# The first block's norm factor is moved behind its products, with x and weights rounded plane by plane, in an eight-core streaming encoder layer

## The chip, the cores and the metric

The kernel runs as one program on the 8 NeuronCores of one Trainium2 chip. The metric is the device time of the slowest core in microseconds, lower is better. TensorE (PE) multiplies, VectorE (DVE), ScalarE (ACT) and GpSimd (POOL) work element by element, SyncE (SP) issues the transfers. Each engine has its own instruction stream in program order, and the streams meet only through semaphores.

## The reference

One layer of a chunk-causal encoder, for 2048 prompt frames and 32 sample frames of width 1024:

```python
h = rmsnorm(x, norm1_g)              # x * rsqrt(mean(x*x) + 1e-6) * g
proj = h @ w_in                      # q, k, v | RWKV-7 features | gates
xs = pf + (prev - pf) * mu           # token shift of the RWKV features
# decay, iclr and gate from small lora products of xs; delta-rule scan; group norm
x = x + merged @ w_out               # merged = sum of sigmoid(gate) * branch
x = x + (silu(h2 @ w_gate) * (h2 @ w_up)) @ w_down
```

The norm factor of a frame is one number for all features. It can multiply `x` ahead of the product with `w_in` or the product behind it.

## The kernel before

Each core owns 256 prompt frames and computes the RWKV state of all frames before them itself, from a prefix of 1792 frames in 7 blocks of 256 (with 4 frames of halo, `XB` = 260). Features lie on partitions, and x has `KD` = 8 planes of 128 features. Block b loads `xr` (one transfer of 1040 KB), normalises it and multiplies it with nine weight planes (`PRE_PLANES`), which stay in SBUF. Every fp32 operand of a large product is split in two parts of type fp32r, a rounded one (`hh`, `pw_hi`) and the rest (`hl`, `pw_lo`). A product is then 8 times three matmuls (hi hi, hi lo, lo hi, L805) into one PSUM bank. ScalarE reads the bank scaled by 1 - mu into `rw` (L1141), and VectorE adds the frame before times mu (`lerp`, L1513), which frees the bank. Products of blocks use two banks in turn, so the product two tiles later waits for this lerp.

The norm of a block: ScalarE squares x (L1112), VectorE adds the eight planes in three steps (L1500), TensorE multiplies with ones (tile `("ms", b)`, L747), VectorE copies the sum to `rs` (L1527), ScalarE takes log and exp (L1119, L1121; the log table may need a load at L1077), VectorE scales the eight planes (`xr`, L1489), and then in two halves ScalarE rounds (`hh`, L1129) and VectorE forms the rest (`hl`, L1510). Block 0's product waits for the first `hl`. The load of the next block's x waits on SP for both (`n_lo`, L636), as it overwrites `xr`.

The weight planes `pw_raw` are loaded at the start (L613), rounded on ScalarE (`pw_hi`, L1090), and their rest overwrites the raw plane (`pw_lo`, L1478, VectorE).

Beside the products runs the scan: pairs of 64-frame chunks pass through the streams `elementwise` (L861 is its lora product and L867 the head sums; they need tanh of plane 0, L1183), `inverse` (packed 32x32 products, L828) and `chain`. The order on each engine is written out by hand. Every stream yields a tag, and `run` (L168) emits the instructions of all streams of an engine by tag; of equal tags the stream named first goes first. `TP` = 44 tag units are a pair and `HOP` = 4. A tag is no time: it only fixes the order. Functions that set tags around the change: `Plan` (L197) for tiles, `norm_tag` (L535) for the norm's parts, `x.end` for what reads a product. Block 0's planes have tags 21.6, 34.4, 43.2, 50.4, 58, 73.6, 82.4, 90.4 and 98.4, and their ends are 31.1, 39.9, 47.9, 55.9, 67.1, 79.9, 88.7, 95.9 and 103.5. Block 1's square is at 42.8, its adds at 54.4, its first `hl` at 102.4, its second `hh` at 105.8 and its second `hl` at 107.6. The first tanh table load and tanh are at 65, and L861 of pair 0 is at 67.2.

Of the kernel before, what the change touches and what calls it, by code (L numbers as in the profile page):

```python
# [18 lines left out]
HALO = 4  # L19
# [165 lines left out]
LATE = (0, 1, 6, 7, 3, 4)  # L185

# [10 lines left out]
class Plan:  # L197


    def __init__(self):  # L200
# [67 lines left out]
        first_late = min(i for i, x in enumerate(tiles) if x.tag >= self.t_b)  # L268
        for i, x in enumerate(tiles):

            late = x.tag >= self.t_b
            x.bank = LATE[(i - first_late) % len(LATE)] if late else i % 2
            x.before, last[x.bank] = last.get(x.bank), x
            for m, part in enumerate(x.parts):
# [4 lines left out]
            e = "A" if x.key[0] in ("G", "sc", "vt", "tr", "pv") or x.key in (("ms", "2"), ("ms", "3")) else "V"  # L279
            count[e] += 1  # L280
            self.freed[x.key] = e, count[e]
# [6 lines left out]
def hybrid_layer(nc, xpre, xfull, w, w_down, col, mats, masks, lora_in, kv_cache, st_in, shift_in,  # L288
                 y, st_p, st_s, shift, kv_own, kv_s):
    plan = Plan()  # L290
    with ExitStack() as ctx:
# [88 lines left out]
        picked = new("picked", [128, 4, NSC])  # L380
        mxs = new("mxs", [128, 3, 4])
# [35 lines left out]
        p_mid = sem("block_half_read")  # L417
        n_sq, n_add, n_ln, n_rs, n_h, n_hi, n_lo = (sem(n) for n in (
# [116 lines left out]
        def norm_tag(b, part):  # L535
# [3 lines left out]
            if b == 0:  # L539
                return {"ld": 0.1, "sq": 0.4, "add": 0.45, "ln": 0.55, "h": 0.6, "hi": 0.7, "lo": 0.75, "hi1": 0.76, "lo1": 0.77}[part]  # L540
# [64 lines left out]
        def _(sp):  # L605
            def start():
                yield 0.0
                sp.dma_start(cst[:], col).then_inc(cst_ld, 16)
                yield 0.15
                sp.dma_start(mat[:], mats).then_inc(mat_ld, 16)  # L610
                for i in range(PRE_PLANES):
                    yield 0.2 + 0.1 * i
                    sp.dma_start(pw_raw[:, i], w[i]).then_inc(pw_ld[i], 16)  # L613
                    if i == 2:
                        sp.dma_start(lora[:, 0], lora_in[:, 0]).then_inc(tab_ld, 16)
                        sp.dma_start(mask[:], masks).then_inc(tab_ld, 16)
# [5 lines left out]
            def inputs():  # L622
                for n, b in enumerate(NORMS):
                    yield norm_tag(b, "ld")
                    if b == "F":

                        sp.wait_ge(n_lo, 2 * n)
# [6 lines left out]
                    if n:  # L634

                        sp.wait_ge(n_lo, 2 * n)  # L636
# [60 lines left out]
        def _(pe):  # L697
# [30 lines left out]

            def product():
                for x in plan.tiles:  # L730
# [4 lines left out]
                    if kind == "ms":  # L735
# [5 lines left out]
                        else:  # L741
                            i = NORMS.index(which)
                            pe.wait_ge(n_add, 3 * (i + 1))
# [8 lines left out]
                    for m, part in enumerate(x.parts):  # L752
# [12 lines left out]
                        if kind == "P":  # L765
                            mv = hh, hl
                            if x.key[2] == 0:
                                pe.wait_ge(n_lo, 2 * x.key[1] + 1)
                        elif kind in ("A", "G"):
                            mv = hhf, hlf  # L770
                            c0 = F0 if n == XA else CH if n == MT else 0
                            if x.key == ("A", 0):
                                pe.wait_ge(n_lo, 2 * NBLK + 2)
# [14 lines left out]
                        for i, k in enumerate(ks):  # L788
                            if x.key == ("W", 0):
# [3 lines left out]
                            if i == 4 and len(ks) > 4:  # L793
                                yield x.mid + 2.8 * m
                                if kind == "P" and x.key[2] == 0:
                                    pe.wait_ge(n_lo, 2 * x.key[1] + 2)
# [272 lines left out]
            run(product(), elementwise(), inverse(), chain(), outputs())  # L1069

        @block.scalar
        def _(act):
# [29 lines left out]
            def norms():  # L1102
                for i, b in enumerate(NORMS):
                    x_, s_, h_, _, n = norm_bufs(b)
                    yield norm_tag(b, "sq")
                    act.wait_ge(x_ld, 16 * (i + 1))
# [6 lines left out]
                    if b == 0:  # L1113
                        log_table()
# [5 lines left out]
                    act.wait_ge(n_ln, i + 1)  # L1120
                    act.activation(r_[:, 0:n], r_[:, 0:n], ACT.Exp, scale=-0.5).then_inc(n_rs, 1)  # L1121
                    for m in range(2):
# [5 lines left out]
                        act.wait_ge(n_h, KD * i + 4 * m + 4)  # L1128
                        act.activation(h_[:, 4 * m:4 * m + 4], x_[:, 4 * m:4 * m + 4], ACT.Copy).then_inc(n_hi, 1)  # L1129

            def dense_out():
                for x in plan.tiles:
                    kind, b, n = x.key[0], x.bank, x.n
                    if kind == "P":
                        _, blk, i = x.key
                        yield x.end
                        wait_done(act, *x.key)
# [3 lines left out]
                        act.activation(rw[blk % 2][:, i, :], PS[:, b, HALO:XB], ACT.Copy, scale=omu[:, i:i + 1]).then_inc(xs_a, 1)  # L1141
# [244 lines left out]

            act.wait_ge(ini, NINI)
# [85 lines left out]
        def _(dve):  # L1473
            def prefix_weights():
                for i in range(PRE_PLANES):
                    yield (0.5, 0.56, 0.85)[i] if i < 3 else 0.6 + 0.1 * i
# [14 lines left out]
            def norms():  # L1491
                for i, b in enumerate(NORMS):
                    x_, s_, h_, l_, n = norm_bufs(b)
                    r_ = rsf if b == "F" else rs
                    yield norm_tag(b, "add")
                    dve.wait_ge(n_sq, i + 1)
                    for m, half_ in enumerate((4, 2, 1)):
                        if m:
                            dve.wait_ge(n_add, 3 * i + m)
# [6 lines left out]
                    for m in range(2):  # L1506
                        yield norm_tag(b, ("lo", "lo1")[m])
                        dve.wait_ge(n_hi, 2 * i + m + 1)
# [7 lines left out]
            def dense_out():  # L1516
                n_xs = 0
                for x in plan.tiles:
                    kind, b, n = x.key[0], x.bank, x.n
                    if kind == "ms" and x.key[1] in NORMS:  # L1520
                        i = NORMS.index(x.key[1])
                        yield x.tag + (0.9 if x.key[1] else 0.02)
                        wait_done(dve, *x.key)
                        if i:

                            dve.wait_ge(n_h, KD * i)
# [478 lines left out]
```

## Time and profile before

| | us |
|---|---|
| median of 3 runs | 1039.88 |
| lowest and highest | 1039.52, 1056.31 |
| profiled execution | 1030.55 |
| its span, slowest of 8 cores | 1028.8 |
| spans of the cores | 1024.9 to 1028.8 |

A span runs from the first to the last instruction of a core. In a timeline a row has start, duration, engine, line, operation and tiles, and in brackets the idle time before it and what ended it. In the chain a row is one link: the work, wait or transfer that held up what came next.

### The profile page before, as it was taken

Reading aid. Unit: us, or ns where it says so; the run is one execution under the profiler, and the core shown is the slowest. Engines: PE = TensorE matmul, PEld = TensorE weight load, DVE = VectorE, ACT = ScalarE, POOL = GpSimd, SP = SyncE. Lnnn points to the kernel's source line nnn. Section 1 sums busy time; section 2 is a strip of 40 time slices with the busy share of each in tenths; the row PEclk is TensorE's granted clock in tenths of the full one; section 3 lists DMA queues with packets and bytes.
Section 4 is the critical chain, followed back from the end, with each engine's and each line's share of the span. In section 5 each row is a group of like instructions: output and inputs, shape, how many; then the busy total and the mean of one; then the engine's idle time right before and its main releaser. Section 6 shows DMA issues by size and latency. Waiting matters only on the chain.

```text
span 1028.8 us, 43716 instructions; the slowest of 8 cores (1024.9 to 1028.8 us)
## 1 busy us (share of the span) xinstructions
PE 937.1 (91%) x20101; PEld 859.1 (84%) x20101; DVE 619.3 (60%) x1128; ACT 540.2 (53%) x1018; POOL 256.7 (25%) x248
## 2 busy tenths in 40 slices
PE   1989999999998998988999988988899999999996
PEld 1878888888887887877879876877789899999996
DVE  5574657655664574475556655555457967777533
ACT  5654655566546555555546545554345655555441
POOL 0221131213121311321112221310000336555441
PEclk9999999999999999998989998999799999999998
DMA  8210101001001001012223322011125746556561
GB/s 263 52 44 3 45 4 44 6 4 46 3 4 46 3 11 54 4 47 64 85 67 101 104 59 65 25 68 44 44 75 174 251 141 193 186 182 181 174 184 57
DMA packets 30901, 82.47 MB, mean 80 GB/s; under 512 B 3584, under 2 KB 13696, under 8 KB 30592
## 3 DMA queue, kind: packets, MB, share of 16 engines
q1 hardware_dynamic: 30720, 79.70, 25.2%
q8 instruction: 158, 2.59, 1.0%
q14 instruction: 23, 0.19, 0.1%
HBM read 77.98 MB, written 1.80 MB: 78 GB/s over the span
## 4 chain that ended last, share of the span: by engine, by line
PE 69%; DVE 13%; ACT 10%; issue 5%; DMA 2%; POOL 0%; DVEq 0%; SPq 0%; ACTq 0%
PE PS L805 42%; PE PS L828 7%; ACT L1077 2%; PE PS L861 2%; DMA xr<-xpre 2%; PE PS L867 2%; ACT wh L1100 2%; PE PS L1022 1%; PE PS L839 1%; ACT ktl L1183 1%; DVE sq L1500 1%; PE PS L1014 1%; DVE xr L1489 1%; PE PS L1005 1%; PE PS L819 1%
## 5 line engine op out<-in xcount | busy, mean ns | idle before, releaser
L1100 ACT ACTIVATE wh<-raw 128x1024 fp32r<-128x1024 f32 (+1 forms) x120 | 125.2, 1044 | 123.2 <-PE PS L805 116.9
L805 PE MATMUL PS<-hh,pw_hi 128*128 128x260 f32 x504 | 159.2, 316 | 9.1 <-DVE hl L1510 6.1
L1486 DVE TENSOR_TENSOR wl<-raw,wh 128x1024 fp32r<-128x1024 f32 (+1 forms) x86 | 106.4, 1239 | 69.0 <-ACT wh L1100 68.2
L805 PE MATMUL PS<-hl,pw_hi 128*128 128x260 f32 x504 | 144.8, 287 | 1.0 <-issue 1.0
L805 PE MATMUL PS<-hh,pw_lo 128*128 128x260 f32 x504 | 144.6, 287 | 0.0
L828 PEld LDWEIGHTS PS<-pack,pack 32*32 32x32 f32 x8704 | 90.7, 107 | 40.5 <-issue 14.0
L828 PE MATMUL PS<-pack,pack 32*32 32x32 f32 x8704 | 105.5, 196 | 19.4 <-issue 6.1
L1448 POOL TENSOR_SCALAR tt<-pack,parity 128x256 f32<-128x256 f32 x34 | 33.1, 984 | 317.6 <-DVE pack L1714 317.6
L805 PEld LDWEIGHTS PS<-hh,pw_hi 128*128 128x128 f32 x504 | 97.2, 193 | 18.0 <-issue 9.7
L805 PE MATMUL PS<-h2h,wh 128*128 128x260 f32 x352 | 99.5, 283 | 2.2 <-DVE h2l L1629 2.2
L805 PEld LDWEIGHTS PS<-hl,pw_hi 128*128 128x128 f32 x504 | 97.2, 193 | 4.1 <-issue 4.0
L805 PE MATMUL PS<-h2l,wh 128*128 128x260 f32 x352 | 99.3, 282 | 0.0
L805 PE MATMUL PS<-h2h,wl 128*128 128x260 f32 x352 | 99.2, 282 | 0.0
L805 PE MATMUL PS<-hhf,wh 128*128 128x260 f32 (+2 forms) x288 | 96.0, 333 | 2.0 <-issue 2.0
L805 PEld LDWEIGHTS PS<-hh,pw_lo 128*128 128x128 f32 x504 | 97.4, 193 | 0.0
L1456 POOL TENSOR_TENSOR wl<-raw,wh 128x1024 fp32r<-128x1024 f32 (+1 forms) x34 | 79.4, 2334 | 57.5 <-ACT wh L1100 57.5
L1238 ACT ACTIVATE pack<-PS 128x256 f32<-128x256 f32 (+1 forms) x119 | 45.1, 379 | 82.7 <-PE PS L828 34.3
L805 PE MATMUL PS<-hlf,wh 128*128 128x260 f32 (+2 forms) x288 | 86.7, 301 | 0.0
L805 PE MATMUL PS<-hhf,wl 128*128 128x260 f32 (+2 forms) x288 | 86.6, 301 | 0.0
L1077 ACT ACT_TABLE_LOAD x43 | 55.2, 1283 | 33.6 <-DVE ktl L1661 28.4
L805 PEld LDWEIGHTS PS<-h2h,wh 128*128 128x128 f32 x352 | 66.1, 188 | 2.4 <-DVE h2l L1629 2.4
L1513 DVE SCALAR_TENSOR_TENSOR rw<-PS,cst,rw 128x256 f32<-128x256 f32 x63 | 30.3, 482 | 62.5 <-ACT rw L1141 62.2
(258 smaller groups left out, 2337.4 us busy)
## 6 DMA issues: line engine op xcount, KB each, us to landing
raw<-w SPq DMA_DIRECT2D x96, 512.0 KB, 3.9
raw<-w_down SPq DMA_DIRECT2D x16, 512.0 KB, 4.1
xr<-xpre SPq DMA_DIRECT2D x7, 1040.0 KB, 7.0
pw_raw<-w SPq DMA_DIRECT2D x9, 512.0 KB, 14.1
raw<-w_down SPq DMA_DIRECT2D x8, 384.0 KB, 3.9
xff<-xfull SPq DMA_DIRECT2D x1, 1424.0 KB, 6.1
xres<-xfull SPq DMA_DIRECT2D x1, 1040.0 KB, 9.0
y<-xres SPq DMA_DIRECT2D x8, 130.0 KB, 2.0
```

The lines of the kernel that those rows point to most:

```text
L805: mm = pe.matmul(PS[:, b, 0:n], wt, mov[:, kk_, c0:c0 + n], start=starts and a == 0, stop=stops and a == 2)
L819: mm = pe.matmul(PS[half(c), B_I[par ^ c], at0 + CH * j:at0 + CH * j + CH], lhs[half(par), j, cols], rhs_[half(par), j, cols], start=True, ...
L828: mm = pe.matmul(PS[quarter(q), b, 32 * h:32 * h + 32], lhs[quarter(q), h, :], rhs_[quarter(q), h, :], start=True, stop=True)
L861: mm = pe.matmul(PS[:, bk, PW * j:PW * j + PW], lora[rows, 0, 128 * j:128 * j + 128], x1s(p, 0, rows), start=True, stop=True)
L867: pe.matmul(PS[:, B_E, :], mat[:, M_HEAD], flat(nn[p % 2]), start=True, stop=True).then_inc(eT, 1)
L1077: act.preload_act_table_set(name)
L1100: act.activation(wh[i][:, 0:n], raw[raw_buf[u]][:, 0:n], ACT.Copy).then_inc(hi_done, 1)
L1238: act.activation(out, from_, ACT.Copy).then_inc(iA, 1)
L1448: pool.tensor_scalar(tt[p % 2][:, :, 32 * k:32 * k + 32], qd[:], parity[:, k:k + 1], None, ALU.mult).then_inc(iG, 1)
L1456: pool.tensor_tensor(wl[i][:, 0:n], raw[raw_buf[u]][:, 0:n], wh[i][:, 0:n], ALU.subtract).then_inc(lo_done["G"], 1)
L1486: dve.tensor_tensor(wl[i][:, 0:n], raw[raw_buf[u]][:, 0:n], wh[i][:, 0:n], ALU.subtract).then_inc(lo_done["V"], 1)
L1513: return dve.scalar_tensor_tensor(out=out, in0=prev, scalar=cst[:, C_MU + i:C_MU + i + 1], in1=out, op0=ALU.mult, op1=ALU.add)
```

## The change

For block 0 alone the products take x times the weight of the norm, and the factor `rs0` multiplies each product behind it (`rated`, on VectorE, for all 260 columns). ScalarE's `rw` and VectorE's lerp read `rated` instead of PSUM. x of block 0 comes in four transfers of two planes, `hh` and `hl` of it are made plane by plane, and TensorE waits for each plane. The square of it is in two halves, and POOL adds. The ones product moves behind the first plane's product into a bank of its own (5), and log reads it from PSUM. `pw_hi` and `pw_lo` get other tags. The `mats` transfer moves behind the second weight plane, and the first weight plane goes in front of most of x. TensorE begins with 20 fp32 matmuls on zeros, and ScalarE with the load of the log table. The load of block 1's x waits for block 0's planes and squares. Semaphore counts that the new waits shift are adapted (left out below).

```diff
+FIRST_SUM = 5
+WARM = 20
...
-            add(("ms", b), 0.5 if b == 0 else t0 - TP + (4.32 if b == 2 else 1.0) * HOP, XB, [None])
+            add(("ms", b), t0 + 3.0 * HOP if b == 0 else t0 - TP + (4.32 if b == 2 else 1.0) * HOP, XB, [None])
...
+        rated = [place(f"rated{i}", [128, XB], at_c + 2048 * n) for i, n in enumerate((11, 12))]
+        rs0 = place("rs0", [128, XB], at_c + 2048)
...
             if b == 0:
-                return {"ld": 0.1, "sq": 0.4, "add": 0.45, "ln": 0.55, "h": 0.6, "hi": 0.7, "lo": 0.75, "hi1": 0.76, "lo1": 0.77}[part]
+                return {"ld": 0.1, "hi": 0.4, "lo": 0.44, "sq": 0.5, "add": 0.55, "ln": plan.by["P", 0, 0].mid - 0.5}[part]
...
                 sp.dma_start(cst[:], col).then_inc(cst_ld, 16)
-                yield 0.15
-                sp.dma_start(mat[:], mats).then_inc(mat_ld, 16)
-                for i in range(PRE_PLANES):
+                for m in range(KD // 2):
+                    sp.dma_start(xr[:, 2 * m:2 * m + 2], xpre[:, 2 * m:2 * m + 2, 0:XB]).then_inc(x0_ld[m], 16)
+                    if m == 0:
+                        sp.dma_start(pw_raw[:, 0], w[0]).then_inc(pw_ld[0], 16)
+                for i in range(1, PRE_PLANES):
                     yield 0.2 + 0.1 * i
                     sp.dma_start(pw_raw[:, i], w[i]).then_inc(pw_ld[i], 16)
+                    if i == 1:
+                        sp.dma_start(mat[:], mats).then_inc(mat_ld, 16)
...
-                    if n:
-
-                        sp.wait_ge(n_lo, 2 * n)
+                    if n == 1:
+                        sp.wait_ge(x0_lo, KD)
+                        sp.wait_ge(n_sq, 2)
+                    else:
+
+                        sp.wait_ge(n_lo, 2 * n - 2)
                     sp.dma_start(xr[:], xpre[:, :, BT * b:BT * b + XB]).then_inc(x_ld, 16)
...
+            def warm():
+
+
+                yield 0.1
+                pe.wait_ge(ini, NINI)
+                for i in range(WARM):
+                    pe.matmul(PS[:, FIRST_SUM, 0:256], sts[0][:, 0:2].rearrange("p a w -> p (a w)"), flat(sts[0]), start=True, stop=True)
...
                         for i, k in enumerate(ks):
+                            if x.key == ("P", 0, 0):
+                                pe.wait_ge(x0_lo, k + 1)
...
             def prefix_weights():
                 for i in range(PRE_PLANES):
-                    yield (0.42, 0.5, 0.6)[i] if i < 3 else 0.5 + 0.1 * i
+                    yield (0.42, 0.6, 0.7, 0.8, 30.0, 33.0, 36.0, 39.0, 42.0)[i]
...
+                    if b == 0:
+                        for k in range(KD):
+                            yield norm_tag(b, "hi") + (0.01 * k if k < 3 else 0.02 + 0.01 * k)
+                            if k % 2 == 0:
+                                act.wait_ge(x0_ld[k // 2], 16)
+                            act.activation(hh[:, k], xr[:, k], ACT.Copy, scale=cst[:, C_N1 + k:C_N1 + k + 1]).then_inc(x0_hi, 1)
+                        yield norm_tag(b, "sq")
+                        for m in range(2):
+                            act.activation(sq[:, 4 * m:4 * m + 4], xr[:, 4 * m:4 * m + 4], ACT.Square).then_inc(n_sq, 1)
+                        yield norm_tag(b, "ln")
+                        wait_done(act, "ms", b)
+                        log_table()
+                        act.activation(rs0[:], PS[:, FIRST_SUM, 0:XB], ACT.Ln, bias=bias[:, 0:1], scale=1.0 / D).then_inc(evac["A"], 1)
+                        wait_freed(act, "ms", b)
+                        act.activation(rs0[:], rs0[:], ACT.Exp, scale=-0.5).then_inc(n_rs, 1)
+                        continue
...
                         yield x.end
-                        wait_done(act, *x.key)
+                        from_ = PS[:, b, HALO:XB]
+                        if blk:
+                            wait_done(act, *x.key)
+                        else:
+                            from_ = rated[i % 2][:, HALO:XB]
+                            act.wait_ge(x0_rated, i + 1)
...
+            log_table()
             act.wait_ge(ini, NINI)
...
+                yield norm_tag(0, "add")
+                for m in range(2):
+                    c0 = 4 * m
+                    pool.wait_ge(n_sq, m + 1)
+                    pool.tensor_tensor(sq[:, c0:c0 + 2], sq[:, c0:c0 + 2], sq[:, c0 + 2:c0 + 4], ALU.add).then_inc(n_add, 1)
+                    pool.wait_ge(n_add, 2 * m + 1)
+                    pool.tensor_tensor(sq[:, c0], sq[:, c0], sq[:, c0 + 1], ALU.add).then_inc(n_add, 1)
+                pool.wait_ge(n_add, 4)
+                pool.tensor_tensor(sq[:, 0], sq[:, 0], sq[:, 4], ALU.add).then_inc(n_add, 1)
...
             def prefix_weights():
                 for i in range(PRE_PLANES):
-                    yield (0.5, 0.56, 0.85)[i] if i < 3 else 0.6 + 0.1 * i
+                    yield (0.425, 0.61, 0.71, 0.81, 31.5, 34.0, 37.0, 40.0, 42.5)[i]
...
+                            dve.wait_ge(x0_hi, k + 1)
+                            dve.scalar_tensor_tensor(out=hl[:, k], in0=xr[:, k], scalar=cst[:, C_N1 + k:C_N1 + k + 1], in1=hh[:, k],
+                                                     op0=ALU.mult, op1=ALU.subtract).then_inc(x0_lo, 1)
...
                         _, blk, i = x.key
+                        from_ = PS[:, b, HALO - 1:XB - 1]
+                        if blk == 0:
+                            from_ = rated[i % 2][:, HALO - 1:XB - 1]
+                            yield x.end - 0.2
+                            wait_done(dve, *x.key)
+                            if i == 0:
+                                dve.wait_ge(n_rs, 1)
+                            if i >= 2:
+                                wait_freed(dve, "P", 0, i - 2)
+                            dve.tensor_tensor(rated[i % 2][:], PS[:, b, 0:XB], rs0[:], ALU.mult).then_inc(x0_rated, 1)
                         yield x.end + 0.4
                         n_xs += 1
                         dve.wait_ge(xs_a, n_xs)
-                        lerp(rw[blk % 2][:, i, :], PS[:, b, HALO - 1:XB - 1], i).then_inc(evac["V"], 1)
+                        lerp(rw[blk % 2][:, i, :], from_, i).then_inc(evac["V"], 1)
```

## Rows read from the trace of the kernel before

**Rows 1.** The page: span, chain that ended last, one costly group of POOL
```profile
span 1028.8 us, 43716 instructions; the slowest of 8 cores (1024.9 to 1028.8 us)
...
PE 69%; DVE 13%; ACT 10%; issue 5%; DMA 2%; POOL 0%; DVEq 0%; SPq 0%; ACTq 0%
...
L1456 POOL TENSOR_TENSOR wl<-raw,wh 128x1024 fp32r<-128x1024 f32 (+1 forms) x34 | 79.4, 2334 | 57.5 <-ACT wh L1100 57.5
```

**Rows 2.** The chain in order of time: start, duration, what
```profile
1.16 9.02 DMA xr<-xpre
...
22.11 2.38 DVE hl L1510 x2
...
32.91 8.90 PE PS L805 x72
41.80 1.12 PE PS L861 x16
...
60.58 1.24 DVE hl L1510
...
61.84 8.33 DMA xr<-xpre
```

**Rows 3.** The timeline of TensorE, ones product and the first products
```profile
16.08 1.23 PE L747 MATMUL PS<-sq,mat 128*128 128x260 f32 x2 [16.08 <-DVE sq L1500]
...
23.41 0.56 PE L805 MATMUL PS<-hh,pw_hi 128*128 128x260 f32 x1 [6.10 <-DVE hl L1510]
...
23.98 0.42 PE L805 MATMUL PS<-hh,pw_lo 128*128 128x260 f32 x1
24.20 0.42 PE L805 MATMUL PS<-hh,pw_hi 128*128 128x260 f32 x1
...
28.91 0.28 PE L805 MATMUL PS<-hl,pw_hi 128*128 128x260 f32 x1
```

**Rows 4.** The timeline of ScalarE, 27 to 61 us
```profile
27.86 1.05 ACT L1090 ACTIVATE pw_hi<-pw_raw 128x1024 fp32r<-128x1024 f32 x1
...
32.62 1.94 ACT L1112 ACTIVATE sq<-xr 128x2080 f32<-128x2080 f32 x1 [0.28 <-DMA xr<-xpre]
...
39.47 1.28 ACT L1077 ACT_TABLE_LOAD   x1
40.76 0.31 ACT L1183 ACTIVATE rw<-rw 64x128 f32<-64x128 f32 x1
...
59.21 1.07 ACT L1129 ACTIVATE hh<-xr 128x1040 fp32r<-128x1040 f32 x1 [0.56 <-DVE xr L1489]
```

**Rows 5.** The timeline of VectorE: the last initial tile, then lerps and adds
```profile
3.28 0.16 DVE L1901 TENSOR_SCALAR ika<-cst 128x4 f32<-128x4 f32 x1
...
36.61 0.48 DVE L1513 SCALAR_TENSOR_TENSOR rw<-PS,cst,rw 128x256 f32<-128x256 f32 x1 [3.36 <-ACT rw L1141]
37.01 2.43 DVE L1500 TENSOR_TENSOR sq<-sq 128x1040 f32<-128x1040 f32 x3
39.48 0.48 DVE L1513 SCALAR_TENSOR_TENSOR rw<-PS,cst,rw 128x256 f32<-128x256 f32 x1
```

**Rows 6.** TensorE at pair 1; then stretches: us, busy, PEclk, DMA, GB/s
```profile
62.53 0.86 PE L861 MATMUL PS<-rw,lora 64*128 64x128 f32 x8 [2.49 <-ACT ktok L1238]
...
64.00:66.00 2.00, 1.80 (x11) 0.50 1.10 175
```

**Rows 7.** Line L613's transfers; then DMA of 20 to 34 us in 40 slices
```profile
L613 SPq DMA_DIRECT2D pw_raw<-w x9: 432/700/1212, 2.6 to 9.7; - x9
...
DMA to landing us min/median/max: 10.7/14.1/17.5
...
DMA  7996998998999999868789794479999964100000
GB/s 304 386 316 234 304 304 339 421 363 339 410 410 334 339 382 341 283 206 185 159 146 170 145 122 104 107 184 261 315 321 368 351 229 143 45 0 0 0 0 0
DMA packets 2114, 3.28 MB, mean 234 GB/s; under 512 B 511, under 2 KB 1535, under 8 KB 2114
```

More of the change, by code:

```diff
@@ L267, in __init__ @@
         quanta, count, last = 0, {"A": 0, "V": 0}, {}
[L268 to L272, printed above, removed]
+        order = [x for x in tiles if x.key != ("ms", 0)]
+        first_late = min(i for i, x in enumerate(order) if x.tag >= self.t_b)
+        for i, x in enumerate(order):
+            x.bank = LATE[(i - first_late) % len(LATE)] if x.tag >= self.t_b else i % 2
             x.before, last[x.bank] = last.get(x.bank), x
+        self.by["ms", 0].bank, self.by["ms", 0].before = FIRST_SUM, None
+        for x in tiles:
             for m, part in enumerate(x.parts):
@@ L417, in hybrid_layer @@
         p_mid = sem("block_half_read")
+        x0_ld = [sem(f"x0_ld{i}") for i in range(KD // 2)]
+        x0_hi, x0_lo, x0_rated = sem("first_hi"), sem("first_lo"), sem("first_rated")
         n_sq, n_add, n_ln, n_rs, n_h, n_hi, n_lo = (sem(n) for n in (
@@ L767, in product @@
                             if x.key[2] == 0:
-                                pe.wait_ge(n_lo, 2 * x.key[1] + 1)
+                                if x.key[1]:
+                                    pe.wait_ge(n_lo, 2 * x.key[1] - 1)
                         elif kind in ("A", "G"):
@@ L794, in product @@
                                 yield x.mid + 2.8 * m
-                                if kind == "P" and x.key[2] == 0:
-                                    pe.wait_ge(n_lo, 2 * x.key[1] + 2)
+                                if kind == "P" and x.key[1] and x.key[2] == 0:
+                                    pe.wait_ge(n_lo, 2 * x.key[1])
                             if part:
@@ L1067, in outputs @@
                     pe.matmul(fourp(B_E)[:, :, 0:w_], mat[:, M_MEAN], sqo[:, :, 0:w_], start=True, stop=True).then_inc(oT, 1)
-            run(product(), elementwise(), inverse(), chain(), outputs())
+            run(warm(), product(), elementwise(), inverse(), chain(), outputs())
         @block.scalar
@@ L1104, in norms @@
                     x_, s_, h_, _, n = norm_bufs(b)
+                    if b == 0:
[13 more added lines that the diff above has]
+                        act.activation(rs0[:], rs0[:], ACT.Exp, scale=-0.5).then_inc(n_rs, 1)
+                        continue
                     yield norm_tag(b, "sq")
-                    act.wait_ge(x_ld, 16 * (i + 1))
+                    act.wait_ge(x_ld, 16 * i)
                     if i:
@@ L1494, in norms @@
                     r_ = rsf if b == "F" else rs
+                    if b == 0:
+                        for k in range(KD):
+                            yield norm_tag(b, "hi") + (0.01 * k if k < 3 else 0.02 + 0.01 * k) + 0.001
+                            dve.wait_ge(x0_hi, k + 1)
+                            dve.scalar_tensor_tensor(out=hl[:, k], in0=xr[:, k], scalar=cst[:, C_N1 + k:C_N1 + k + 1], in1=hh[:, k],
+                                                     op0=ALU.mult, op1=ALU.subtract).then_inc(x0_lo, 1)
+                        continue
                     yield norm_tag(b, "add")
-                    dve.wait_ge(n_sq, i + 1)
+                    dve.wait_ge(n_sq, i + 2)
                     for m, half_ in enumerate((4, 2, 1)):
                         if m:
-                            dve.wait_ge(n_add, 3 * i + m)
+                            dve.wait_ge(n_add, 3 * i + 2 + m)
                         dve.tensor_tensor(s_[:, 0:half_], s_[:, 0:half_], s_[:, half_:2 * half_], ALU.add).then_inc(n_add, 1)
@@ L1519, in dense_out @@
                     kind, b, n = x.key[0], x.bank, x.n
-                    if kind == "ms" and x.key[1] in NORMS:
+                    if kind == "ms" and x.key[1] in NORMS[1:]:
                         i = NORMS.index(x.key[1])
-                        yield x.tag + (0.9 if x.key[1] else 0.02)
+                        yield x.tag + 0.9
                         wait_done(dve, *x.key)
-                        if i:
-                            dve.wait_ge(n_h, KD * i)
+                        if i > 1:
+                            dve.wait_ge(n_h, KD * (i - 1))
                         dve.tensor_copy((rsf if x.key[1] == "F" else rs)[:, 0:n], PS[:, b, 0:n]).then_inc(evac["V"], 1)
```

19 lines of the change are left out of this document (9 added, 10 removed).

## The prediction

> **What bounds the kernel now.** I read the page first. The profiled span is 1028.8 us, and the chain that ended last runs 69% of its time through TensorE and 13% through VectorE [rows 1]. Everything after the start is one fixed order on TensorE, so a change that works only before about 60 us is worth what it moves the whole tail by, and I looked at nothing behind 90 us. Next I read the chain in order of time [rows 2]. The reader is to see four things in it. The load of block 0's x takes from 1.16 to 10.2 us. The serial norm (square, adds, ones product, log, exp, scaling, rounding) ends with `hl` at 24.5. Then 72 matmuls run without a gap from 32.91 to 41.80, where the first lora product (L861) starts; I call that start Z, and it is my marker for the head start. From about 50 to 61.8 the chain is VectorE alone, it ends with the second `hl` of block 1, and this frees `xr`, so block 2's x is loaded (61.84 to 70.2), on which the chain waits again. The third view is the timelines of TensorE [rows 3], ScalarE [rows 4] and VectorE [rows 5], and last the DMA view [rows 7].
>
> **What the change takes away at the front.** Products now need no norm: plane k of x is scaled by its weight, rounded (ScalarE) and its rest formed (VectorE) as its pair of planes lands. One of the two table loads leaves the path. The first product stood at 23.41 [rows 3]. Now TensorE first runs 20 fp32 matmuls of 128x256 from about 3.5 us: its wait for the initial tiles ends with VectorE's last small one at 3.28 + 0.16 [rows 5]. The one fp32 product of 128x260 before took 1.23 us as two instructions, of which roughly 0.35 is the depth of the pipe; 0.87 between starts fits the 0.22 us that a one-pass matmul of 260 columns takes between 23.98 and 24.20, four times over. That spacing is 1.2 GHz. By 28.91, 5.5 us after the first product, a matmul takes 0.28 instead of 0.42 us [rows 3], and 72 of them take 8.90 us [rows 2], 0.124 each: 2.4 GHz. So six warm matmuls go at 0.87 and fourteen at half of it: 3.5 + 5.3 + 6.1 = about 15 us (20.9 if the clock does not rise). Block 0's first product plane ends near 18, against 28.9 before. Of the 8.4 us head start, and of the 5.2 instead of 3.0 us for that plane, the question is what survives.
>
> **What is late next: weights, then block 1's x.** The nine weight planes are issued from 2.6 to 9.7 us and land 10.7 to 17.5 us after issue, so the last lands at 27.2 and the middle one at 21.1 [rows 7]. The change leaves the bytes ahead of planes 2 to 8 the same, so I leave those landings where they are; three more x transfers cost SP about 2 us of issuing, into a queue that is 15 us deep. ScalarE's new order is: planes 1 to 3, log and exp, plane 4, first `rw`, planes 5 to 7, second `rw`, plane 8, then the square of block 1's x (tag 42.8), and only then the third `rw` (47.9). Plane 8 is rounded by 27.2 + 1.05 = 28.3 to 28.5 [rows 4, 7]. The square then waits for block 1's x. Before, that x was issued at 24.5 and landed at 32.6, and the square started on it with 0.28 us of idle time [rows 4]; that was no wait worth removing. Now SP issues it at about 16 us (it needs eight planes rounded and both halves squared), behind the weights in the same queue. 3.28 MB were still to move after 20 us, x included; at the rate of the first 16 slices, 345 GB/s on the mean, that takes 9.5 us, so 29.5. The other bound takes only the idle shares of the engines out of the old 32.6: over the slices from 26 to 32 they add up to about 1.2 us, so 31.4 [rows 7]. The small transfers between weights and x remain, so I take the middle, L = 30.4.
>
> **From L to Z.** In ScalarE's and VectorE's order: square 1.94, third `rw` and its lerp 0.91, three adds 2.47, `rated` for plane 3 0.44, its `rw` 0.54, table load 1.29, tanh 0.31 [rows 4, 5]: 7.9 us. Z = 30.4 + 7.9 = 38.3, against 41.8, which is a gain of 3.5. The bounds: L = 29.5 gives 4.4, L = 31.4 gives 2.5; and however early x came, plane 8 holds the square until 28.5, so 5.4 is the most. `rated` is a product of PSUM with an SBUF tile; I price it by the 0.48 us lerp of 128x256 [rows 5], with 0.40 to the next start.
> POOL takes the five adds of block 0. It does 1024 columns in 2.33 us [rows 1], so the longest row of them is about 4 us and the ones product follows at 18 to 19. They hide under the weights, since nothing before plane 4 (21.1) needs them; without that cover each would be on the path of every `rw`. The removed wait at 32.9 and the warm clock are hidden in the same way: TensorE will have planes 0 to 3 done by about 32 and stands idle between them. The warm matmuls are thus worth nothing here, as even an end at 20.9 leaves plane 3 done before 35, when `rated` for it comes up.
>
> The table load bears the one page figure that would turn the sign. The row has the load at 39.47 and the tanh at 40.76, 1.29 us apart [rows 4]. The Trainium skill, "ScalarE: Activation LUTs", section "What ACT_TABLE_LOAD costs", puts a switch at 2.66 us with a drain; by that Z would be 39.7 and the whole sum 0.9 us slower than before. The trace disagrees, and the trace decides.
>
> **What is given back from 50 to 62 us.** Every plane of block 0 now costs VectorE one more operation, and ScalarE's `rw` may only follow it. For plane 5 this is hidden in an idle stretch. For planes 6, 7 and 8 it falls into the stretch where VectorE is the chain. Plane 6: `rated` (tag 88.5) and lerp (89.1) are neighbours on VectorE, while before ScalarE had long done the `rw`; so 0.40 for the operation and 0.6 of waiting for the `rw`: 1.0. Plane 7: one scaling stands between the two, so 0.40 and 0.1: 0.5. Plane 8: `rated` (103.3) comes behind the first `hl` (102.4). ScalarE has this plane's `rw` (103.5) in front of the second `hh` (105.8), and that one in front of the next table load and the copy of `ktok`. Before, the second `hh` started at 59.21 and the second `hl` at 60.58 [rows 2, 4]; now the order is `hl`, `rated`, `rw`, `hh`, `hl`, which ends 1.6 later than before relative to the first `hl`. Sum 1.0 + 0.5 + 1.6 = 3.1 us, and 3.3 for the copy. Queued behind are block 2's x load on SP and L861 of the next pair on TensorE, which waited 2.49 us for that copy already [rows 6]. If a bubble is filled by other work, 1.2 (three operations alone) is the least; the most is 3.3 and 0.8 of clock, below.
> Net: 3.5 - 3.1 = 0.4 us. The rest of the kernel is moved, not changed: the edits there count semaphores anew.
>
> **The rivals.** (1) *More of it stays.* x and weights come early or the bubbles are filled: gain at Z of 5.4 less a give-back of 3.1 is 2.3; less 1.2 it is 4.2; with no give-back 5.4. For it: every term is bounded only by in-order reading. Against: VectorE has no gap in the chain there. Times 1034.5 to 1038. (2) *Slower through the clock.* TensorE stood idle from 60.0 to 62.5, and had 0.50 of its clock from 64 to 66 [rows 6]. The stretch becomes about 2.4 us longer (ends 3.3 later, begins 1.0 later). If the clock then stays at 1.2 GHz for the 5.3 us seen at the start instead of the some 3.8 seen here, half of 1.5, 0.75 us, is lost, and with L = 31.4 and 3.3 the sum is 2.5 - 3.3 - 0.75: 1.6 us slower, 1041.5. It decides once the give-back and the clock exceed the gain at Z. The Trainium skill, "TensorE: Matmul & The Clock Gate", section "Part 1: The HAM clock gate", says that throttled is the default and activity releases it; the drop in [rows 6] agrees, and by it the new idle stretches among planes 1 to 4 drop the clock too, at no cost while those are covered. (3) *The whole head start is kept:* 8.4 at the first product, 2.3 of the slow plane, 1.1 of the wait at 32.9, so 11.8 us, about 1028. For it: only the chain's picture before. Against: the square in front of the third `rw`.
>
> **How the numbers follow.** The profiled execution took 1030.55 us for its span of 1028.8; the median of the runs is 1039.88, 9.3 more, of which the trace shows nothing, so I move the median by the same difference: 1039.88 - 0.4 = 1039.5. Forecast (1038 to 1041) 0.55; rival 1 0.25; rival 2 (to 1042) 0.14; rival 3 0.04; more than that slower 0.02. The range 1034.5 to 1042 takes in both near rivals. About 2%, or 20.8 us, is what a measurement of this kernel can tell from no change; to gain that, nearly all the 23.4 us ahead of the first product would have to go. So faster 0.01, same 0.98, slower 0.01.
>
> **What would show it.** Right: warm matmuls from 3.5 to about 15; last weights at 27; block 1's square at 30.4 after a wait on DMA; L861 at 38.3; `rated` and lerp of plane 6 with ScalarE's `rw` between them and VectorE idle; the second `hh` behind the last `rw`; block 2's x issued near 61.4 and landed near 69.8 (70.2 before). Wrong: x of block 1 landing before 28 or after 32, the third `rw` ahead of the square, or a shift at 70 us that differs from that at 38 by less than 1.2.

## The result and the profile after

| | before | changed |
|---|---|---|
| median, us (12 runs each) | 1039.86 | 1044.42 |
| lowest, us | 1036.53 | 1041.04 |
| profiled execution, us | 1030.55 | 1048.33 |
| its spans by core, us | 1024.9 to 1028.8 | 1029.3 to 1046.2 |

The ratio of the changed kernel to the one before is 1.005 (95% interval 1.0033 to 1.0068), about 5 us slower. On another chip it was 1.0038 (1.0016 to 1.0059). So the change lies within 2%, but on the other side of no change than my 0.4 us of gain, and outside my range. Single runs have a slow state that the ratios leave out, and the profiled execution of the changed kernel is longer than its median, so I use differences between profiles only for places, and ratios for totals.

The page of the changed kernel, head and chain, to set beside [rows 1]:

```profile
span 1046.2 us, 43821 instructions; the slowest of 8 cores (1029.3 to 1046.2 us)
...
PE 960.1 (92%) x20141; PEld 876.4 (84%) x20141; DVE 620.9 (59%) x1131; ACT 540.8 (52%) x1024; POOL 263.7 (25%) x253
...
PE 71%; DVE 11%; ACT 9%; issue 6%; DMA 2%; SPq 1%; POOL 0%; DVEq 0%; ACTq 0%
```

TensorE's share of the chain rose by 2 points, and "issue" (nothing in the profile is waited for) from 5 to 6%. The chain in order of time, for [rows 2]:

```profile
16.84 17.00 DMA xr<-xpre
33.86 1.94 ACT sq L1155
35.79 0.41 ACT rw L1187
...
41.71 1.18 PE PS L888 x16
...
63.75 1.28 ACT L1104
65.04 0.31 ACT rw L1229
65.35 0.49 ACT ktok L1284
...
65.98 2.08 PE PS L888 x16
...
117.58 3.32 issue
120.90 1.24 PE PS L832 x4
```

The reader sees both parts of the story. At the front the chain is block 1's x and the square behind it, as predicted, but the x lands at 33.86 and not at 30.4, so L888 (L861 before) starts at 41.71 against 41.80: the head start is gone. The landing shows in the DMA view of 20 to 34 us. The bytes are those of [rows 7], 3.28 MB, but where the load before ended behind a run of slices at 9, this one thins out over its last 4 us:

```profile
DMA  7998897998997988679898987877554431100000
```

At 117.58 there is something that the prediction had no word for: TensorE stands 3.3 us for "issue". The start itself is on TensorE's timeline, for [rows 3]:

```profile
3.20 10.93 PE L751 MATMUL PS<-st 128*128 128x256 f32 x40 [3.20 <-DVE ika L1974]
13.78 0.47 PE L832 MATMUL PS<-hh,pw_hi 128*128 128x260 f32 x1
14.09 0.28 PE L832 MATMUL PS<-hl,pw_hi 128*128 128x260 f32 x1
```

The warm matmuls end at 14 (I had 15), and the first products run at once with 0.28 us, at the higher clock level, 9.6 us ahead of before. Next ScalarE and then VectorE around planes 6 and 8, for [rows 4, 5]:

```profile
54.92 0.51 ACT L1187 ACTIVATE rw<-rated,omu 128x256 f32<-128x256 f32 x1 [2.16 <-DVE rated L1602]
...
62.26 0.51 ACT L1187 ACTIVATE rw<-rated,omu 128x256 f32<-128x256 f32 x1 [1.89 <-DVE rated L1602]
62.68 1.05 ACT L1170 ACTIVATE hh<-xr 128x1040 fp32r<-128x1040 f32 x1
```

```profile
54.46 0.42 DVE L1602 TENSOR_TENSOR rated<-PS,rs 128x260 f32<-128x260 f32 x1
55.46 0.48 DVE L1576 SCALAR_TENSOR_TENSOR rw<-rated,cst,rw 128x256 f32<-128x256 f32 x1 [0.58 <-ACT rw L1187]
...
61.80 0.42 DVE L1602 TENSOR_TENSOR rated<-PS,rs 128x260 f32<-128x260 f32 x1
62.80 0.48 DVE L1576 SCALAR_TENSOR_TENSOR rw<-rated,cst,rw 128x256 f32<-128x256 f32 x1 [0.58 <-ACT rw L1187]
63.76 1.24 DVE L1573 TENSOR_TENSOR hl<-xr,hh 128x1040 fp32r<-128x1040 f32 x1 [0.47 <-ACT hh L1170]
```

The bubbles have the predicted size, 0.58 us of idle VectorE between `rated` and its lerp, and the second `hh` stands behind the last `rw`. The second `hl` starts 22.05 us after Z (63.76 - 41.71), and before it was 18.78. TensorE's wait of [rows 6] is 4.94 us where it was 2.49, and the clock falls for longer (stretches: us, TensorE busy, granted clock, DMA share, GB/s):

```profile
65.98 1.41 PE L888 MATMUL PS<-rw,lora 64*128 64x128 f32 x9 [4.94 <-ACT ktok L1284]
```

```profile
64.00:66.00 2.00, 0.02 (x2) 0.84 0.00 0
66.00:68.00 2.00, 2.00 (x17) 0.50 0.72 205
68.00:70.00 2.00, 2.00 (x12) 0.50 1.19 163
70.00:72.00 2.00, 2.00 (x11) 0.50 0.49 160
```

**Marks along the kernel.** To find where the rest went I took from each core's ScalarE timeline the start of its first read of every pair's lora product (`zz` from PSUM), 17 marks. The table gives medians over the eight cores of the mark or of the length between two marks, one profiled execution per kernel.

| kernel | mark 0 | mark 1 | 0 to 1 | 2 to 3 | 8 to 9 | 12 to 13 |
|---|---|---|---|---|---|---|
| before | 42.9 | 64.5 | 21.5 | 33.3 | 37.5 | 44.0 |
| changed | 42.9 | 68.2 | 25.2 | 38.8 | 33.6 | 47.0 |
| changed, other chip | 41.7 | 67.0 | 25.2 | 36.7 | 33.7 | 47.3 |

So +3.7 us between pairs 0 and 1, then +5.5 at 2 to 3, -3.9 at 8 to 9, +3.0 at 12 to 13. Between pairs 1 and 2 it is 45.6 before and 45.7 in the changed kernel. The shift isn't rigid. The 3.3 us stall lies in 2 to 3: it falls in the middle of a product, between two matmuls with no semaphore between them, and the next one is at the lower clock level (0.59 and 0.42 us):

```profile
117.17 0.29 PE L832 MATMUL PS<-hh,pw_hi 128*128 128x260 f32 x1
117.29 0.28 PE L832 MATMUL PS<-hl,pw_hi 128*128 128x260 f32 x1
120.90 0.59 PE L832 MATMUL PS<-hh,pw_lo 128*128 128x260 f32 x1 [3.32 <-issue]
121.28 0.42 PE L832 MATMUL PS<-hh,pw_hi 128*128 128x260 f32 x1
```

The DMA view of the changed kernel has a second queue, kind "instruction". From 108 to 118 us, while block 3's x moves, nothing of it; from 118 to 120 one packet:

```profile
DMA packets 988, 1.02 MB, mean 102 GB/s; under 512 B 8, under 2 KB 988, under 8 KB 988
...
q1 hardware_dynamic: 988, 1.02, 50.0%
...
DMA packets 53, 0.06 MB, mean 31 GB/s; under 512 B 8, under 2 KB 52, under 8 KB 52
...
q1 hardware_dynamic: 52, 0.05, 6.7%
q8 instruction: 1, 0.02, 3.1%
```

The bytes per slice of 118 to 120 us show where it is: the eleventh of 40 slices of 0.05 us, so at 118.5.

```profile
GB/s 208 166 166 146 104 42 21 21 21 21 328 0 0 0 0 0 0 0 0 0 0 0 0 0 0 0 0 0 0 0 0 0 0 0 0 0 0 0 0 0
```

The one before it had started at 107.2, and TensorE goes on at 120.90, 2.4 us after the packet. The other cores show the same: beside block 3's load the eight cores have nine stalls for "issue" above 1.2 us (1.6 to 3.3 us), and each ends 2.3 to 2.7 us after the start of a packet of this queue.

In the kernel before, the same load (108 to 116 us) has such a packet within it, and it came in the slice from 112 to 113 us:

```profile
q1 hardware_dynamic: 1040, 1.07, 45.1%
q8 instruction: 1, 0.02, 0.8%
```

That queue carries 159 packets, 2.61 MB, for 40,282 matmuls and weight loads: some 16 KB and 253 instructions a packet. **Theory F**: it brings TensorE its instructions, a packet that falls into an x load comes late, and whether that empties TensorE depends on which instruction the packet boundary falls on, so on how many instructions lie ahead. The kernel before would have its own such stall at 319 to 326 us, where its chain has this row:

```profile
322.43 1.87 issue
```

**Theory W**: the warm matmuls themselves cost clock (the mean granted clock is 0.952 to 0.965 by core, and was 0.968 to 0.973). **Theory N**: the later schedule alone makes the long stretch.

### The profile page after: what moved, and what is told of

Same layout as the page of the kernel before. It is cut to its first block, busy times and chain, and to the rows that moved or that the text cites. A ratio compares the mean times of both kernels' runs of the same rounds, so it can differ in the third digit from the quotient of the medians.

```text
span 1046.2 us, 43821 instructions; the slowest of 8 cores (1029.3 to 1046.2 us)
## 1 busy us (share of the span) xinstructions
PE 960.1 (92%) x20141; PEld 876.4 (84%) x20141; DVE 620.9 (59%) x1131; ACT 540.8 (52%) x1024; POOL 263.7 (25%) x253
## 3 DMA queue, kind: packets, MB, share of 16 engines
q8 instruction: 159, 2.61, 1.0%
## 4 chain that ended last, share of the span: by engine, by line
PE 71%; DVE 11%; ACT 9%; issue 6%; DMA 2%; SPq 1%; POOL 0%; DVEq 0%; ACTq 0%
PE PS L832 43%; PE PS L855 8%; ACT L1104 2%; PE PS L888 2%; PE PS L894 2%; DMA xr<-xpre 2%; ACT wh L1127 2%; DVE sq L1563 1%; PE PS L1041 1%; PE PS L1049 1%; PE PS L866 1%; PE PS L1032 1%; PE PS L934 1%; PE PS L990 1%; PE PS L1050 1%
## 5 line engine op out<-in xcount | busy, mean ns | idle before, releaser
L832 PE MATMUL PS<-hh,pw_hi 128*128 128x260 f32 x504 | 161.6, 321 | 7.9 <-DVE rw L1576 6.7
L832 PEld LDWEIGHTS PS<-h2l,wh 128*128 128x128 f32 x352 | 66.7, 189 | 0.1
```

What stands on the lines that cost most here:

```text
L832: mm = pe.matmul(PS[:, b, 0:n], wt, mov[:, kk_, c0:c0 + n], start=starts and a == 0, stop=stops and a == 2)
```

## The experiments

**1. No warm matmuls, in the changed kernel.**

```diff
-WARM = 20
+WARM = 0
```

> The changed kernel without its 20 warm matmuls. Marks are the first ScalarE read of each pair's lora product (zz from PSUM), median over the cores: before 42.9, 64.5, 109.9, 143.6 for pairs 0 to 3, changed kernel 42.9, 68.2, 113.9, 153.2; pair 8 to 9 takes 37.3 before and 33.6 after. Theory F (TensorE runs out of instructions where the packet that brings the next ones stands behind a block's x load; which packet that is depends on how many instructions lie ahead): the first three marks stay within 0.5 of the changed kernel's, as the warm matmuls are covered, but with some 80 fewer TensorE instructions ahead the long stretch from pair 2 to 3 (39.3) goes back towards 34, and 8 to 9 may become long again; time 2 to 5 us under the changed kernel's. Theory W (the warm matmuls themselves cost clock for the whole run): granted clock back to 0.970 everywhere and no long stretch at any pair. Theory N (the long stretch comes from the 4 us by which the schedule is late): 39.3 stays.

(The 39.3 and 33.7 us there are differences of median marks; the table above has medians of the lengths, 38.8 and 33.3.) Mark 0 is 41.9 and mark 1 67.2, so the warm matmuls are covered at the front; 2 to 3 33.6, 8 to 9 37.9, 12 to 13 44.6. Ratio to before 1.003 (1.0008 to 1.0053), clock 0.957 to 0.965. All three lengths are back within 0.6 us of those of before, though mark 1 is still 2.7 late, which speaks against N. The clock did not come back to 0.970, which speaks against W.

**2. Only the warm matmuls, in the kernel before.**

```diff
+            def warm():
+                yield 0.1
+                pe.wait_ge(ini, NINI)
+                for i in range(WARM):
+                    pe.matmul(PS[:, FIRST_SUM, 0:256], ...)
...
-            run(product(), elementwise(), ...
+            run(warm(), product(), elementwise(), ...
```

> The kernel before with only the 20 warm matmuls put at TensorE's start, into a bank that nothing uses then. They lie in TensorE's idle time before 16 us, so by themselves they cost nothing. Theory F: first marks as before or up to 2.3 us earlier (first product plane at 2.4 GHz), and the stalls without a releaser move: pair 2 to 3 (33.7 before) or another pair that did not stall becomes 3 to 6 us longer, 8 to 9 (37.3) shorter; net between -3 and +5 us. Theory W: clock 0.958 in place of 0.970 over the whole run, +5 us. Theory N: pairs 2 to 3 and 8 to 9 as before.

Marks 42.9 and 64.6 as before; 2 to 3 36.9, 8 to 9 33.5, 12 to 13 47.3, the changed kernel's pattern. Core 0's stall, which the kernel before hadn't:

```profile
119.90 0.38 PE L836 MATMUL PS<-pack,pack 32*32 32x32 f32 x22 [2.08 <-issue]
```

Ratio 1.0011 (0.9983 to 1.0039). So the pattern comes with the 20 matmuls ahead and needs nothing else of the change, and it moves stalls about more than it adds: the total is not to be told from no change. W wanted 5 us, a ratio of 1.0048, and that is outside the interval. The lower clock that it named is there (0.957 to 0.967 by core), at no such cost.

**3. 64 and 84 narrow warm matmuls.** Each warm matmul is four instructions, so by the 253 above 64 of them are as good as one whole packet, and 84 one packet and the changed kernel's phase.

```diff
-WARM = 20
+WARM = 64        # the other kernel: 84
...
-                    pe.matmul(PS[:, FIRST_SUM, 0:256], ..., flat(sts[0]), ...)
+                    pe.matmul(PS[:, FIRST_SUM, 0:64], ..., flat(sts[0])[:, 0:64], ...)
```

> The changed kernel with 64 warm matmuls of 64 columns in place of 20 of 256. Each is two matmul and two weight-load instructions, so 64 of them are 256 instructions, as many as one 16 KB packet of the instruction queue holds at 64 bytes each. Theory F (the stall is set by where the packet boundaries fall against the x loads): this is the same phase as with no warm matmul, so the stretch from pair 2 to 3 is 33.5 to 34.5 (33.8 there, 39.3 with 20) and from pair 8 to 9 37 to 38.5 (38.0 there, 33.6 with 20). Rival (number or length of warm matmuls, or the seconds and chips between runs, make the difference): anything else, as a long 2 to 3 with a short 8 to 9.

> As the run with 64, with 20 more, all of 64 columns. Theory F: the phase of the changed kernel, so pair 2 to 3 takes 36.5 or more and pair 8 to 9 under 34.2, though the warm matmuls differ from its own in number and in length. Rival: as with 64 narrow ones, since only 20 narrow matmuls (a few us before 30 us, where TensorE waits anyway) are added.

| | mark 0 | 2 to 3 | 8 to 9 | 12 to 13 |
|---|---|---|---|---|
| 64 | 52.6 | 34.2 | 36.3 | 43.6 |
| 84 | 61.8 | 37.3 | 33.6 | 47.3 |

A whole packet more gives the old pattern (8 to 9 a little under the expected 37), and 20 matmuls more give the changed kernel's. The queue itself carries 160 packets on six of the cores with 64 and on all with 84, against 159 on every core of the changed kernel, which fits a queue that brings TensorE's instructions. The phase decides, not the number or the length. That narrow ones would be short was wrong: they took 27.6 us for 128 instructions and pushed everything back by 10 us (ratios 1.0131 and 1.0227), which makes the point stronger, since all times at which the loads fall were 10 to 20 us off:

```profile
3.98 27.57 PE L751 MATMUL PS<-st 128*128 128x64 f32 x128 [3.98 <-DVE ika L1974]
31.31 0.57 PE L832 MATMUL PS<-hh,pw_hi 128*128 128x260 f32 x1
31.67 0.42 PE L832 MATMUL PS<-hl,pw_hi 128*128 128x260 f32 x1
```

**4. Block 3's x in four spaced pieces.** The later three wait on `tv`, `p2` and `p3` of pair 1.

```diff
+                    if n == 3:
+                        for m in range(KD // 2):
+                            if m:
+                                yield it(1, (0, 2.5, 3.6, 4.6)[m])
+                                sp.wait_ge(iT, I_T.at(1, ("", "tv", "p2", "p3")[m]))
+                            part = slice(2 * m, 2 * m + 2)
+                            sp.dma_start(xr[:, part], ...)
```

> The changed kernel with block 3's x load (issued at 109.6) cut into four transfers of two planes, the later three issued after TensorE's tv, p2 and p3 of pair 1, some 4 us apart. TensorE's instructions are unchanged. Theory F: the instruction packet that came at 118 in the changed kernel, behind this load, passes between the pieces, the 3.3 us stall in the middle of a product goes, and pair 2 to 3 falls from 39.3 to 36 or less. Rival (the packet is late for another reason, or the stall isn't one of instructions): 37 or more. Cost: the square of block 3's x may wait 1 or 2 us on ScalarE.

2 to 3 went from 38.8 to 34.6 on the median of the cores (34.4 to 35.8 over them; 36.2 to 41.6 in the changed kernel), ratio 1.0008 (0.9979 to 1.0038). From 104 to 118 us three packets of instructions pass (core 5), where the changed kernel has one:

```profile
q1 hardware_dynamic: 545, 0.53, 15.8%
q8 instruction: 3, 0.05, 1.3%
```

TensorE's instructions are the same; only the load that its packets met was moved. This shows the mechanism from its other side. How much of it the total keeps the profiles don't tell: at mark 16 the two profiled executions of the changed kernel stand at 660.8 and 655.7, and this one at 658.1.

**5. The kernel before with its x loads in pieces** (blocks 3 to 6, the same edit in general form).

> The kernel before with the x loads of blocks 3 to 6 cut into four spaced pieces and nothing else. Theory F: the kernel before has its own stall of this kind at 319 to 326, beside block 6's load, where pair 8 to 9 takes 37.3; it falls to 34 or less and pair 2 to 3 stays at 33.7, time 2 to 4 us shorter. Rival: pair 8 to 9 above 36.

8 to 9 is 33.7 (37.5), 2 to 3 is 33.3. So the stall of the kernel before was of the same kind. The ratio is 0.9981 (0.9953 to 1.0008), and the gain is not clear of noise: 6 to 7 grew from 34.2 to 35.7, and mark 16 stands at 655.4 (654.7), so in the profile other stretches take the gain back.

**6. No `rated`.**

```diff
-                        if blk:
-                            wait_done(act, *x.key)
-                        else:
-                            from_ = rated[i % 2][:, HALO:XB]
-                            act.wait_ge(x0_rated, i + 1)
+                        wait_done(act, *x.key)
```

and the same on VectorE, with the product left out, so that block 0's features are not normalised.

> The changed kernel without the multiplication by the norm factor behind block 0's products (rated): ScalarE and VectorE read PSUM as before, so block 0's features are not normalised. It leaves that part of the computation out. Theory of the give-back: the stretch from the mark of pair 0 to that of pair 1 (21.6 before, 25.3 after) goes back to 21.6 to 22, and pair 2's mark from 113.9 to 110 to 110.7. Rival (the clock's fall in the longer idle stretch is the cost, not the operations): it stays above 24. TensorE's instructions are the same in number, so by theory F pair 2 to 3 stays long, 37 or more.

0 to 1 is 21.8 (25.2), mark 1 64.1, 2 to 3 still 37.7. Ratio 0.999 (0.9955 to 1.0026). The give-back is these operations and their order. The ratio doesn't say that they are the whole loss: the edits of experiments 4 and 7 bring it to 1.0008 and 1.0005 each by itself, and three effects can't each be all of it. The intervals are some 3 us to either side, so the places are read from the marks.

**7. Block 1's square late.**

```diff
+            if b == 1 and part in ("sq", "add"):
+                return {"sq": 57.0, "add": 57.6}[part]
```

> The changed kernel with the square and adds of block 1's x put behind ScalarE's fourth rw and VectorE's fourth lerp (tags 57.0 and 57.6 in place of 42.8 and 54.4). Theory L (the landing of block 1's x at 33.9 holds up rw of planes 2 and 3 by ScalarE's order, and with them pair 0): pair 0's mark goes from 42.9 to 38.5 to 39.5, and pair 1's by the same. Rival (weights or TensorE hold it): less than 1 us earlier. The late stall depends on instruction order, which is unchanged on TensorE: pair 2 to 3 stays at 37 or more.

Mark 0 is 39.0 (42.9) and mark 1 64.6; ratio 1.0005 (0.9979 to 1.003). So it was x that held planes 2 and 3, by ScalarE's order; had it been the weights or TensorE, less than 1 us was to be expected.

**8. Late square, and `rated` of planes 6 and 8 moved up.**

```diff
-                            yield x.end - 0.2
+                            yield {6: 86.9, 8: 102.3}.get(i, x.end - 0.2)
```

> The changed kernel with block 1's square put late (as in a_sqlate) and with the rated product of planes 6 and 8 put one VectorE instruction or more ahead of the place next to its lerp (tags 86.9 and 102.3), so that ScalarE's rw runs beside other VectorE work and the second hh is not behind it. Theory of the bubbles: of the 3.5 us given back only the three operations remain, 1.2 us; pair 0's mark 39.0, pair 0 to 1 takes 22.8 to 23.5 (25.6 in a_sqlate), and pair 1's mark is 62 to 62.5, 2.3 us ahead of before. Rival (the operations cost themselves, or the fall of the clock in the idle stretch does): 24.5 or more. Time: 1 to 3 us under a_sqlate's.

0 to 1 is 23.4 (25.5 in experiment 7), mark 1 61.9, 2.6 us ahead of the kernel before. Ratio 0.9985 (0.9962 to 1.0009). ScalarE's `rw` now runs beside a scaling, and VectorE waits 0.18 in place of 0.58 us:

```profile
51.10 0.42 DVE L1604 TENSOR_TENSOR rated<-PS,rs 128x260 f32<-128x260 f32 x1
51.44 0.48 DVE L1547 SCALAR_TENSOR_TENSOR xr<-xr,cst,rs 128x260 f32<-128x260 f32 x1
52.10 0.48 DVE L1578 SCALAR_TENSOR_TENSOR rw<-rated,cst,rw 128x256 f32<-128x256 f32 x1 [0.18 <-ACT rw L1189]
```

**9. With the x loads in pieces.**

> The changed kernel with the late square, the two rated products moved up and block 3's x load in four spaced pieces. Both theories at once (bubbles and order at the front, an instruction packet behind the x load at pair 2): pair 1's mark stays at 62, pair 2 to 3 falls from 37.9 to 34.0 to 35.0, pair 3's mark is 141 to 142 against 143.6 before and 153.2 in the changed kernel; time 1 to 4 us under a_both's, ratio to before 0.994 to 0.998. Rival: the stall only moves to another pair, and the mark of pair 9 is not below 348.

> As a_both_split3, with the loads of blocks 4 to 6 cut in the same way. Theory F: little more than with block 3's, 0 to 1.5 us, since with this phase of the packets only block 3's load met a long stall; rival (short pieces cost SP or the squares time): slower than a_both_split3 by 1 us or more.

2 to 3 is 34.4 in both. Ratios 0.9975 (0.9954 to 0.9996) and 0.997 (0.9944 to 0.9995): these are the only two kernels here that beat the one before clear of noise, by about 3 us. Between them no difference can be told.

**10. The changed kernel again** (its row is in the marks' table).

> The changed kernel once more, on the chip of these runs, since the marks come from one profiled execution each. Pair 0's mark 42 to 43, pair 0 to 1 25.3, pair 2 to 3 36.5 to 39.5 (as in all kernels with this phase), pair 8 to 9 under 34.2; ratio to before 1.003 to 1.007.

Ratio 1.0038. The length of 2 to 3 ranges from 33.3 to 40.8 over the cores: how late a packet comes differs by core and execution.

**11. The third place.**

> a_both_splitall without warm matmuls. Theory F: the two phases differ in a third place, pair 12 to 13 (44.0 before and 44.6 with the phase of no warm matmul, 47.0 with 20 ahead), where own weights are loaded in a row and block loads play no part; with this phase and all block loads in pieces, 2 to 3 takes 34 to 35, 8 to 9 33 to 34.5 and 12 to 13 under 45, and the kernel is 2 to 4 us under a_both_splitall, ratio to before 0.992 to 0.996. Rival (12 to 13 depends on when the pair comes and not on the instruction count): it stays at 47, and no time is gained.

> b_splitall with the 20 warm matmuls at TensorE's start. Theory F: 12 to 13 goes from 43.6 to 47 or near it, while 2 to 3 and 8 to 9 stay at 33 to 34.5, since the x loads now let the packets through; time 2 to 4 us over b_splitall's. Rival: 12 to 13 stays under 45, or 2 to 3 becomes 36.9 as in b_warm20.

Without warm matmuls 12 to 13 is 43.6, with them 47.1, in either order of the front, so this place too follows the instruction count; 2 to 3 and 8 to 9 are at 33.5 to 34.3 in both runs. What stalls TensorE in this third place these runs don't show. The hoped for time did not follow. The ratios are 0.9998 (0.9954 to 1.0043) and 1.0016 (0.9965 to 1.0067), the intervals wide, and in the profile the 3.5 us are lost on both sides of it: without warm matmuls mark 9 is at 349.3 and mark 16 at 652.5, against 346.1 and 648.7 in `a_both_splitall`. What does that stays open.

## Why the prediction was wrong, step by step

- *Warm matmuls to about 15, worth nothing.* Measured 14. Their cover holds (mark 0 is 41.9 without them, 41.7 and 42.9 with). The ones product came at 21.25 and not at 18 to 19, and was covered too. But the warm matmuls were not without effect: 80 instructions shift every packet boundary behind them. I had priced a part of the change by its time alone.
- *"L = 30.4", the landing of block 1's x.* This step failed in size. It was 33.9 on the slowest core (by core the square starts at 32.9 to 34.7, median 33.9; on the other chip at 31.4 to 34.0, median 32.4; before at 31.0 to 32.7, median 32.4). I had assumed that a load queued 8 us earlier behind a full backlog would only gain. Instead the last slices thin out over some 4 us, as if the sixteen DMA engines came to their ends at different times. That reading is argued, since no view here separates the engines and no run varied the backlog. My upper bound, 31.4, was built from the old landing and could only fall below it; a bound from the rows had to allow that no time is gained. Of the 3.5 us gain at Z, 0.1 was left on this chip; on the other, mark 0 is 41.7, so it may have been some 1.2.
- *L to Z in 7.9.* Measured 41.71 - 33.86 = 7.85. The order of ScalarE's work as what turns a landing into a loss is shown by experiment 7.
- *Give-back 3.1, for the copy 3.3.* Measured 3.3 at the second `hl`, 3.5 at the copy of `ktok` (65.26 and 61.81 on ScalarE's timelines, each from its Z) and 3.7 between marks 0 and 1; the bubbles (0.58 each) and the order behind the last `rw` are as predicted. So the term was 0.2 us too small before TensorE starts again, and what is left for its clock up to the mark is 0.2. Block 2's x was issued at 65.03, where I had 61.4. TensorE had 0.50 of its clock in all three stretches from 66 to 72 here, where [rows 6] has one such stretch. The Trainium skill, "TensorE: Matmul & The Clock Gate", section "Part 1: The HAM clock gate", has throttled as the default that activity lifts; the 0.50 after 4.94 us without a matmul agrees. But the 0.75 us that the slower rival put on it doesn't show in the marks, as 1 to 2 grew by 0.1.
- *"The rest of the kernel is moved, not changed."* This step failed in kind. The lengths 2 to 3, 8 to 9 and 12 to 13 changed by +5.5, -3.9 and +3.0 us. Net, by experiment 2, it is not told from nothing (1.0011, interval up to 1.0039), but it hides every shift of 1 to 4 us in a single profile: on the slowest cores mark 3 is 11.2 us late and mark 9 is 7.1.
- *Sum.* With landing and give-back as measured the sum is 0.1 - 3.7, so 3.6 us slower, and the two ratios give 4.0 and 5.2. That they lie so near is in part luck, as the moved stalls are in the ratios and not in this sum. The rival on the slower side had the direction and the give-back (3.3). Yet with L bounded at 31.4 it still had 2.5 us gained at Z, and its clock term didn't come; so it stopped at 1.6, and the range ended at 1042 for that reason.

## What to carry to other kernels

A head start is worth only what the next in-order wait leaves of it: here ScalarE's square of the next block stood in front of reads that were ready, and moving two tags gave the 2.7 to 3.9 us at the first mark that the whole change did not. An operation put between a producer and its reader on an engine that is the chain costs its time and the round trip to the other engine; place another instruction between the two. And where a program streams 40,000 instructions, look at the queue that brings them before blaming a change for a shift far behind it, and compare two versions by marks along the run, not by one span.

## What the runs showed of the hardware that I had not expected

- TensorE stands still when its packet of some 253 instructions comes late beside a 1040 KB load: up to 3.3 us without a matmul, until 2.3 to 2.7 us after the packet's start, and then the lower clock level. Such stalls move with the number of instructions ahead (80 more), come back to the old places after one packet (256 more), and go when the load is spaced (38.8 to 34.6 us).
- fp32 matmuls of 64 columns took 27.57 us for 128 instructions, 0.215 each, and the products behind them still took 0.42 us. The 40 instructions of 256 columns took 10.93 us, 0.27 on the mean, and left the higher level (0.28 us a product).
- Block 1's x, issued at 24.5 near the end of the weights' backlog, landed 8.1 us later. Issued at 16.8 behind all of it, it took 17.0 us and landed at 33.9, 1.2 us later by the clock than when it was issued some 8 us later; on the other chip it landed no earlier on the median of the cores (32.4).
